# Values of a block-causal local attention by chunk of 64 queries instead of by block of 128

**Profile.** One profiled execution on the slowest core, in us unless ns is written; L12 is line 12 of the kernel. 1 busy time (PEld: TensorE's weight loads), 2 busy tenths in 40 slices (PEclk: granted clock), 3 DMA queues, 4 the chain that ended last, 5 costly groups with the idle time before them and its releaser, 6 DMA issues.

```text
span 3113.7 us, 65057 instructions; the slowest of 8 cores (3110.0 to 3113.7 us)
## 1 busy us (share of the span) xinstructions
PE 3031.5 (97%) x24640; PEld 2318.7 (74%) x24640; DVE 1473.5 (47%) x2558; ACT 1392.0 (45%) x2072; POOL 495.7 (16%) x908
## 2 busy tenths in 40 slices
PE   5699999999999999999999999999999999999999
PEld 3377777777777777777777777777777777777777
DVE  4535626355362653626445263553626446263431
ACT  5635436264461645526354362644516354262520
POOL 1011212112121111212111121111212112121111
PEclk9699999999999999999999999999999999999999
DMA  9386978869688796988969788696977969788786
GB/s 193 62 137 96 163 113 133 137 104 162 105 141 130 113 159 100 150 137 158 165 125 172 111 135 135 107 145 106 145 125 119 145 98 151 112 132 141 123 139 117
DMA packets 163308, 407.57 MB, mean 131 GB/s; under 512 B 48192, under 2 KB 56768, under 8 KB 163008
## 3 DMA queue, kind: packets, MB, share of 16 engines
q0 software_dynamic: 142464, 378.59, 77.2%
q1 hardware_dynamic: 20544, 24.82, 2.9%
HBM read 768.73 MB, written 14.20 MB: 251 GB/s over the span
## 4 chain that ended last, share of the span: by engine, by line
PE 94%; ACT 2%; DMA 2%; issue 1%; DVE 1%; SPq 0%; ACTq 0%; DVEq 0%; POOLq 0%
PE ps L333 65%; PE ps L518 21%; PE ps L502 2%; PE ps L343 2%; PE ps L374 1%; PE ps L492 1%; PE ps L431 1%; ACT pT L763 1%; DMA o_mv<-den 1%; DMA w<-WA 1%; PE ps L457 1%; ACT L763 0%; PE ps L475 0%; DVE mx L910 0%; DMA x<-xT 0%
## 5 line engine op out<-in xcount | busy, mean ns | idle before, releaser
L333 PE MATMUL ps<-mx,w 128*128 128x288 bf16 x13312 | 1648.9, 287 | 8.1 <-DVE mx L910 3.9
L333 PEld LDWEIGHTS ps<-mx,w 128*128 128x128 bf16 x13312 | 1303.0, 98 | 347.4 <-issue 15.7
L1300 DVE TENSOR_TENSOR act<-ps,rs 128x576 bf16<-128x576 f32 x352 | 266.6, 757 | 979.3 <-PE ps L333 953.4
L518 PE MATMUL ps<-act,w 128*128 128x288 bf16 x5632 | 714.8, 286 | 0.0
L856 ACT ACTIVATE rs<-ps 128x576 f32<-128x576 f32 x352 | 229.2, 651 | 1076.8 <-PE ps L333 1076.6
L518 PEld LDWEIGHTS ps<-act,w 128*128 128x128 bf16 x5632 | 548.8, 98 | 159.5 <-issue 5.8
L1352 POOL DMA_DIRECT2D w<-WA x536 | 285.0, 533 | 1733.8 <-PE ps L333 1359.2
L333 PE MATMUL ps<-xa,w 128*128 128x288 bf16 x3328 | 428.7, 287 | 1.0 <-DVE xa L910 1.0
L333 PEld LDWEIGHTS ps<-xa,w 128*128 128x128 bf16 x3328 | 324.8, 98 | 86.8 <-issue 2.3
L1352 POOL DMA_DIRECT2D w<-WD x256 | 135.3, 529 | 860.3 <-PE ps L333 433.8
L763 ACT ACTIVATE pT<-ps 128x1024 bf16<-128x1024 f32 (+1 forms) x192 | 182.4, 1002 | 31.6 <-PE ps L431 30.0
(11 more groups left out here) (127 smaller groups left out, 1799.1 us busy)
## 6 DMA issues: line engine op xcount, KB each, us to landing
w<-WA POOLq DMA_DIRECT2D x536, 512.0 KB, 7.7
w<-WD POOLq DMA_DIRECT2D x256, 352.0 KB, 4.7
x<-xT SPq DMA_DIRECT2D x16, 576.0 KB, 10.5
yT<-x SPq DMA_DIRECT2D x15, 576.0 KB, 7.4
mkcTs<-mkcT POOLq DMA_DIRECT2D x16, 128.0 KB, 10.9
vall<-mvc POOLq DMA_DIRECT2D x64, 32.0 KB, 10.0
x<-memT SPq DMA_DIRECT2D x4, 256.0 KB, 10.7
o_mk<-den SPq DMA_DIRECT2D x8, 128.0 KB, 12.9
```

Of the source, the lines that this page charges most:

```text
L333: m = e.matmul(ps[u][:, 512 * b:512 * b + H], wv[:, kc, co:co + 128], src[:, kc, H * si:H * si + H], start=kc == 0, stop=kc == 7)
L518: m = e.matmul(ps[0][:, 512 * si:512 * si + H], wv[:, k % 11, :], act[:, k, H * si:H * si + H], start=k == 0, stop=k == NJ - 1)
L1300: e.tensor_tensor(out=halves(act[:, j, :]), in0=u2(UPS[j % 2][1]), in1=halves(rs[rs_slot.get((s, "silu", j), 0)][:]), op=ALU.mult).then_in ...
```

**Old kernel.**

- median of 3 runs: 3115.57 us (3115.22 to 3115.66)
- profiled execution, its own time: 3115.22 us
- its span, slowest core: 3113.7 us
- cores: 3110.0 to 3113.7 us, granted clock 0.988 to 0.990
- TensorE matmul busy: 3031.5 us (97%)
- VectorE busy: 1473.5 us (47%)
- ScalarE busy: 1392.0 us (45%)
- values of `w` items (L502), 248 matmuls: 67.3 us busy
- scores of `w` items (L431), 248 matmuls: 41.2 us busy
- zeroing (L1085, L1086), 248 operations on VectorE: 0.165 us each
- TensorE idle until the zeroing was done: 1.1 us in all
- denominators of `w` and `ws` items (L1098), VectorE, 160 operations: 101.6 us busy

**Computes.**

```python
CHUNK = 64; HEAD_DIM = 64; N_HEADS = 8; KV_HEADS = 2
WINDOW = 128; WIN_CHUNKS = WINDOW // CHUNK
...
def window_attention_prompt(q, k, v, sink):
    ...
    kb = jnp.concatenate([kp[:, i:i + nc] for i in range(WIN_CHUNKS + 1)], axis=2)
    vb = jnp.concatenate([vp[:, i:i + nc] for i in range(WIN_CHUNKS + 1)], axis=2)
    key_block = jnp.arange((WIN_CHUNKS + 1) * CHUNK) // CHUNK
    valid = (jnp.arange(nc)[:, None] + key_block[None, :]) >= WIN_CHUNKS
    o = sink_attention(qb, kb, vb, sink, valid)   # softmax with a learned sink in the denominator
...
def layer(...):
    u = rms_norm(x, attn_norm_g) @ w_in           # q, k, v, short convolution, memory queries
    ...
    mix = concat(rms_norm(a), rms_norm(cy), rms_norm(mo))
    h = x + mix @ w_out
    gate, up = jnp.split(rms_norm(h, ffn_norm_g) @ w_gate_up, 2, axis=-1)
    y = h + (jax.nn.silu(gate) * up) @ w_down
```

**Change tried.** For `w` items the values are computed by chunk `c` of 64 queries: chunk 0 takes the whole block of keys before and the lower 64 keys of its own, chunk 1 the upper 64 keys of the block before and all of its own. The 64-key parts are matmuls on 64 rows of the array, in pairs on the lower and the upper half (`tile_position`). Results are laid out with one PSUM bank for each chunk, both heads in it, where before a bank held one head. The zeroing on VectorE is gone, the values wait for the exponentials alone. VectorE's denominators and ScalarE's copy of the values wait until both heads are done, and ScalarE's copy of a `w` item also waits for the denominators' reads. The access patterns of these two follow the new layout. `ws` and the memory items stay as they were. The first item of the first prompt group has no block of keys before it.

The first hunks, which drop the signal `v_msk`, are left out.

```diff
...
@@ -283,11 +283,23 @@
                 return pb[lo, :, TP:T]
             if item[0] == "m":
                 return pb[lo, int(item[1]), 0:TP]
-            return a_f[lo, :, TP:T] if item == "ws" else a_f[lo, :, 128 * int(item[1]):128 * int(item[1]) + 128]
+            if item == "ws":
+                return a_f[lo, :, TP:T]
+            return a_f[lo, :, 128 * int(item[1]):128 * int(item[1]) + 128].rearrange("p a (c t) -> p c a t", c=2)
+
+        def chunks(ap):
+
+            return ap.rearrange("p (c a t) -> p c a t", c=2, a=4)
+
+        def window_bank(lo, h):
+
+            return ps[3][lo, :].rearrange("p (c h a t) -> p c h a t", c=2, h=2, a=4)[:, :, h]
 
         def raw_values(k, h):
 
             item = ITEMS[k]
+            if item[0] == "w" and item != "ws":
+                return window_bank(slice(64 * h, 64 * h + 64), h)
             n = {"ms": 128, "ws": 256}.get(item, 512)
             v = ps[3][64 * h:64 * h + 64, 512 * h:512 * h + n]
             if item == "ms":
@@ -467,7 +479,7 @@
                 bank(u)
                 pp = pT[2 * (k % 2):2 * (k % 2) + 2]
                 for h in range(2):
-                    w.wait_ge(*(v_msk.at(s, k, h) if item in ("w0", "w1", "w2", "w3") else a_exp.at(s, k, h)))
+                    w.wait_ge(*a_exp.at(s, k, h))
                 if item == "ws":
                     w.wait_ge(*ld_c["vc"].at(s))
                     for h in range(2):
@@ -495,12 +507,23 @@
                 else:
                     p = int(item[1])
                     w.wait_ge(*a_v.at(s))
-                    k0 = 0 if 4 * g + p > 0 else 1
+                    before = p - 1 if p else 5 + l
+                    first = 4 * g + p == 0
+
+                    def block(kd, c, h, lo=slice(0, 128), **more):
+
+                        queries = pp[h][lo, kd, :].rearrange("p (a t) -> p a t", a=4)[:, :, 64 * c:64 * c + 64]
+                        return e.matmul(ps[u][:, 512 * c + 256 * h:512 * c + 256 * h + 256], vones(p if kd else before, h)[lo], queries, **more)
+
+                    low, high = slice(0, 64), slice(64, 128)
                     for h in range(2):
-                        for kd in range(k0, 2):
-                            vi = p if kd else p - 1 if p else 5 + l
-                            m = e.matmul(ps[u][:, 512 * h:512 * h + 512], vones(vi, h), pp[h][:, kd, :], start=kd == k0, stop=kd == 1)
-                        m.then_inc(*mm_pv.mark(s, k, h))
+                        block(1, 0, h, low, start=h == 0, stop=first and h == 1, tile_position=(0, 0))
+                        if not first:
+                            block(0, 1, h, high, start=h == 0, stop=False, tile_position=(64, 0))
+                    for h in range(2):
+                        if not first:
+                            block(0, 0, h, start=False, stop=h == 1)
+                        block(1, 1, h, start=first and h == 0, stop=h == 1).then_inc(*mm_pv.mark(s, k, h))
                 free[u] = [a_dln.at(s, k), v_lift.at(s, k)] if item[0] == "m" else [v_den.at(s, k), a_lift.at(s, k)]
 
             def down(s):
@@ -776,8 +799,10 @@
                         m = e.activation(out=d[64 * h:64 * h + 64, 0:n], in_=ps[3][64 - 64 * h:128 - 64 * h, 512 * h:512 * h + n],
                                          func=AF.Ln)
                 else:
+                    if item != "ws":
+                        w.wait_ge(*v_den.at(s, k))
                     for h in range(2):
-                        w.wait_ge(*mm_pv.at(s, k, h))
+                        w.wait_ge(*mm_pv.at(s, k, h if item == "ws" else 1))
                         m = e.activation(out=place_of(k, h), in_=raw_values(k, h), func=AF.Copy)
                     m.then_inc(*a_lift.mark(s, k))
                     w.wait_ge(*v_den.at(s, k))
@@ -1075,16 +1100,6 @@
                     e.tensor_copy(out=mvb[l][:, 2 * kt:2 * kt + 2], in_=mst[2 + kt].rearrange("p (c h n) -> p c h n", c=2, h=2)).then_inc(
                         *v_mem.mark(l, "v%d" % kt))
 
-            def masks(s, k):
-
-                g, l = ORDER[s]
-                for h in range(2):
-                    p = pT[2 * (k % 2) + h]
-                    w.wait_ge(*a_exp.at(s, k, h))
-                    if k or g:
-                        e.memset(p[0:64, 0, :].rearrange("p (a t) -> p a t", a=4)[:, :, 64:128].bitcast(F32), 0.0)
-                    e.memset(p[64:128, 1, :].rearrange("p (a t) -> p a t", a=4)[:, :, 0:64].bitcast(F32), 0.0).then_inc(*v_msk.mark(s, k, h))
-
             def denominators(s, k):
 
                 l = ORDER[s][1]
@@ -1094,10 +1109,15 @@
                         w.wait_ge(*st_m[i].at(MEMSTEP[s - 1] if s else 0))
                 w.wait_ge(*a_sink.at())
                 for h in range(2):
-                    w.wait_ge(*mm_pv.at(s, k, h))
-                    m = e.tensor_tensor(out=den[k % 2][64 * h:64 * h + 64, 0:n].rearrange("p (a q) -> p a q", a=4),
-                                        in0=ps[3][64 - 64 * h:128 - 64 * h, 512 * h:512 * h + n].rearrange("p (a q) -> p a q", a=4),
-                                        in1=esink[64 * h:64 * h + 64, 4 * l:4 * l + 4].unsqueeze(2).to_broadcast([64, 4, n // 4]), op=ALU.add)
+                    w.wait_ge(*mm_pv.at(s, k, h if ITEMS[k] == "ws" else 1))
+                    o, sink = den[k % 2][64 * h:64 * h + 64, 0:n], esink[64 * h:64 * h + 64, 4 * l:4 * l + 4]
+                    if ITEMS[k] == "ws":
+                        m = e.tensor_tensor(out=o.rearrange("p (a q) -> p a q", a=4),
+                                            in0=ps[3][64 - 64 * h:128 - 64 * h, 512 * h:512 * h + n].rearrange("p (a q) -> p a q", a=4),
+                                            in1=sink.unsqueeze(2).to_broadcast([64, 4, n // 4]), op=ALU.add)
+                    else:
+                        m = e.tensor_tensor(out=chunks(o), in0=window_bank(slice(64 - 64 * h, 128 - 64 * h), h),
+                                            in1=sink.unsqueeze(1).unsqueeze(3).to_broadcast([64, 2, 4, 64]), op=ALU.add)
                 m.then_inc(*v_den.mark(s, k))
 
             def lift(s, k):
@@ -1114,8 +1134,10 @@
                 o, d = place_of(k), den[k % 2][:, 0:n]
                 if item == "ms":
                     d = d.rearrange("p (c t) -> p c t", c=2)
+                elif item == "ws":
+                    d = d.rearrange("p (a t) -> p a t", a=4)
                 elif item[0] == "w":
-                    d = d.rearrange("p (a t) -> p a t", a=4)
+                    d = chunks(d)
                 if item[0] == "m":
                     w.wait_ge(*v_lift.at(s, k))
                 w.wait_ge(*a_den.at(s, k))
@@ -1150,7 +1172,6 @@
                 w.wait_ge(*a_sq.at(s, "conv"))
                 w.wait_ge(*mm_ns.at(s - 1, "h"))
                 fold(sq[1], 0, s, "conv")
-                masks(s, 0)
                 for k in range(NI):
                     done = sum(FILL[:2 + k])
                     if ITEMS[k][0] == "w":
@@ -1158,8 +1179,6 @@
                     else:
                         lift(s, k)
                     xadds((done + 14) // 22)
-                    if k + 1 < NI and ITEMS[k + 1] in ("w1", "w2", "w3"):
-                        masks(s, k + 1)
                     xadds((done + 20) // 22)
                     divide(s, k)
                     xadds((done + 28) // 22)
```

More of the change, by code:

```diff
@@ L226, in build_program @@
         v_act, v_pb, v_cb, v_den, v_at = signal("v_act"), signal("v_pb"), signal("v_cb"), signal("v_den"), signal("v_at")
-        v_msk, v_car, v_ptl, v_cnv, v_mem, v_lift = [signal(n) for n in ("v_msk", "v_car", "v_ptl", "v_cnv", "v_mem", "v_lift")]
+        v_car, v_ptl, v_cnv, v_mem, v_lift = [signal(n) for n in ("v_car", "v_ptl", "v_cnv", "v_mem", "v_lift")]
         ld_w = [signal("ld_w%d" % i, 16) for i in range(NW)]
@@ L238, in build_program @@
                    a_den, a_silu, a_mem, a_sink, a_cb, a_lift, v_lift, v_set, v_uq, v_kf, v_kh, v_stg, v_add, v_sqs, v_xa, v_mx, v_x, v_act, v_pb, v_cb,
-                   v_den, v_at, v_msk, v_car, v_ptl, v_cnv, v_mem, ld_g, ld_cv] + ld_w + ld_x + list(ld_c.values()) + ld_mvc + ld_m + stores
+                   v_den, v_at, v_car, v_ptl, v_cnv, v_mem, ld_g, ld_cv] + ld_w + ld_x + list(ld_c.values()) + ld_mvc + ld_m + stores
         squares4 = [sq[1], sq[0], xs[0], xs[1]]
```

**After the run.** The edit hardly moved the run time (+0.19%).

The kernel after the change takes 3121.81 us where the kernel before takes 3116.34 (medians of 16 runs each). The ratio is 1.0019 (95% interval 1.0011 to 1.0027): slower, by about a fifth of a per cent. The profiled execution took 3123.03 us, its slowest core 3121.5 us, at a granted clock of 0.988 on every core.

A forecast was written before the change was run, and what follows sets the result against it. TensorE, busy 97% of the span in the attention stages, was taken as the bound. Saving 0.18 us on 60 items gives 10.8 us, less 1 to 2 us in the first stage: 3106 us, range 3101 to 3113.

The forecast's parts named there:

- the forecast 10 us: Local attention values on TensorE: 0.18 us saved on each of 60 items, 10.8 us, before 1 to 2 us off.
- TensorE's saving: Value matmuls of one local attention item: from 0.87 to 0.69 us, so 0.18 us less, 10.8 us over 60 items.
- ScalarE's longer chain: ScalarE copies values after VectorE reads the sums: some tenths of a microsecond per item, hidden by filler in fifteen stages.
- The slack on which that step rested: End of an attention stage: sum of squares ready 1.56 us before TensorE takes it, against 0.72 us given by four items.
- The first step: First attention stage, where filler does not hide the longer chain: 1 to 2 us off the gain.
- The other side: Value matmuls: halves do not overlap or turns cost a drain; 1.03 us an item, 3125 us; chance of slower 0.05.

**Why the prediction was wrong.**

**The main cause.** The change made the kernel 5.5 us slower (3121.81 against 3116.34, ratio 1.0019) because of one wait that its layout brings: ScalarE's copy of the values now starts only when VectorE has read the denominators of both heads. Two runs show it from both sides. The kernel before with nothing but this wait added took 3122.40 us, 5.5 us above the 3116.94 of its own comparison (ratio 1.0018, 1.0005 to 1.0031). The changed kernel with the wait split, so that ScalarE copies head 1 while VectorE still reads the denominators of head 1 in the other partitions, took 3103.18 us, 13.8 us below (ratio 0.9956, 0.9938 to 0.9974). So without the full wait the change is worth more than the forecast 10 us; the full wait costs that and another 5.5 us. With the full wait in both kernels they differ by 0.6 us (3122.40 and 3121.81): the new matmuls then bring next to nothing, since ScalarE then sets the pace, as the lines further down show.

**Why there is a wait.** Before, a bank held one head: of a bank VectorE read one half of the partitions and ScalarE the other, so the two needed no order. Now a bank holds one chunk with both heads, so VectorE for head 0 and ScalarE for head 1 read the same partitions of the same bank, and the kernel puts them in order. The Trainium skill ("PSUM — Partial Sum Buffer", section "PSUM bank collisions raise a hardware error") says that two engines may not touch one bank in the same 32 partitions at once, reads against reads included, while different quadrants of a bank are free. That different halves are free agrees with the trace before: in a memory item ScalarE reads the denominators (two operations, 1.19 us from 1432.55 on) while VectorE reads the values (two, 1.39 us from 1432.68 on), head by head in opposite halves of one bank. No run here shows a collision.

**TensorE's saving: right.** The forecast was 0.18 us an item. Measured was 0.21 us: the values fell from 0.87 to 0.76 us, and the scores before them from 0.54 to 0.45 us, since the turn from half to full rows now stands inside the values. With the wait split by head, the fifteen later attentions gained 12.3 us together, 0.82 us each, where four items of 0.18 us had been forecast, 0.72.

**ScalarE's longer chain, priced at nothing in fifteen steps: this is the step that failed.** The prediction saw that ScalarE's copy would come behind VectorE's reads and took the delay to be hidden by filler in every step but the first. The filler hides the wait of an item from TensorE, and not from ScalarE, whose delay is passed from item to item and comes out at the next place where TensorE needs ScalarE. The fifteen attentions after the first, which were to gain 10.8 us, lost 3.0; with the wait split they gained 12.3. These lines of the kernel after, and of the kernel before, show the chain lose its time in the second prompt item of a middle step (start us, busy us, engine, line):

```profile
1418.71 1.94 ACT L786 ACTIVATE pT<-ps 128x1024 bf16<-128x1024 f32 x2 [0.88 <-PE ps L443]
...
1419.48 1.39 DVE L1119 TENSOR_TENSOR den<-ps,esink 64x512 f32<-64x512 f32 x2 [0.86 <-PE ps L516]
...
1421.02 1.20 ACT L806 ACTIVATE a_f<-ps 64x512 f32<-64x512 f32 x2 [0.37 <-DVE den L1119]
```
```profile
1412.64 1.94 ACT L763 ACTIVATE pT<-ps 128x1024 bf16<-128x1024 f32 x2 [1.06 <-PE ps L431]
1413.19 1.39 DVE L1098 TENSOR_TENSOR den<-ps,esink 64x512 f32<-64x512 f32 x2 [0.70 <-PE ps L502]
...
1414.47 1.19 ACT L781 ACTIVATE a_f<-ps 64x512 f32<-64x512 f32 x2
```

Before, the copy started 0.11 us ahead of the end of the exponentials (1414.47 against 1412.64 + 1.94 = 1414.58). After, it starts 0.37 us behind it (1421.02 against 1420.65), since the denominators end at 1420.87. That is half a microsecond of ScalarE in this item, 0.34 us in the prompt item before it and 0.52 in the one after, and nothing in the fourth. It uses up the time by which the items got shorter: ScalarE's part of an item then needs 4.9 us (exponentials from 1418.71 to 1423.61) where TensorE's needs 4.73. The squares of that step end 39.35 us after its first scores, against 39.12 before. TensorE is 0.93 us ahead of its old pace behind the values of the last prompt item. At the values of the sample item, which need that item's copy to be done, it is 0.74 us ahead, at the sums of the squares 0.63 us, and at the item behind the sums 0.07 us late (41.19 us after the first scores, 41.12 before).

**The slack on which that step rested: read from the wrong sum.** The prediction looked at the last sum of squares, that of the memory heads, and found 1.56 us. The sums of the local attention are ready 7 us earlier and had 0.38 us (ready at 1437.64, taken at 1438.02). Behind them stands ScalarE, which in the kernel before was already back to back from the copy of the third prompt item to the start of those squares, 15 us of which 14.3 are busy. The small slack alone would have cost nothing: with the wait split, the same sums are ready 0.38 us ahead of TensorE again, because ScalarE's chain gets shorter with the items.

**The first step: right in kind, too small.** The forecast took off 1 to 2 us; it lost 3.0 us (40.53 against 37.52 from the first denominators on). There the copy used to be done while VectorE still waited for a store, and was now put behind it. The prediction also named that both engines may start only when both heads' values are done. With that alone the kernel before lost 0.3 us there and nothing in the ratio (3117.06 us, 1.0000, 0.9988 to 1.0011).

**The other side.** The slower case of the prediction had half-row matmuls that do not overlap. They did overlap: eight matmuls of 256 columns one after another would take about 0.9 us, as four took 0.45, and the item took 0.76. What came instead, an order between two readers of one bank, stood in the prediction only as a chain some tenths longer, and got 0.05.

**What to carry to other kernels.**

A new layout in PSUM decides which engines may read at the same time: list for each bank and each half of the partitions who reads it, before and after, and price a new wait on the engine that gets it, by its back-to-back stretches and not by its mean busy share (45% here). Slack is to be read from the first place where the bound engine meets the delayed one, not at the last (here 0.38 us against 1.56). Where two engines must share banks in the same partitions, let them take the halves in opposite order, with a mark for each half: here that turned a loss of 5.5 us into a gain of 13.8.

**What the runs showed that was not expected.**

- The wait cost ScalarE more than the 0.37 us that it stood idle. A copy behind exponentials starts 0.11 us before their end without a wait, and with one 0.15 us after the end of VectorE's operation (1420.87 to 1421.02), so the overlap is lost as well.
- After TensorE had stood for the second half of the sums in the changed kernel, another 0.35 us passed before the next item, put down to no engine. What it is stays open; with the split wait it is gone.
- The turn between half-row and full-row matmuls takes under 0.1 us, by an estimate from these differences: scores to values fell from 0.54 to 0.45 us when both were half-row, and the values took 0.76 us instead of the 0.69 summed from pairs and full matmuls.
